# Merged tiles and feed-forward inputs transposed by the loading transfers instead of TensorE, with the stage's jobs reordered

**Trace summary.** The page is one execution under the profiler, slowest core; times in us unless marked ns, Lnnn a source line. Parts: engine busy times, 40 slices in busy tenths (PEclk is TensorE's granted clock), DMA queues, the critical chain, the costliest instruction groups (busy, mean ns, idle before and its releaser), DMA issues.

```text
span 1528.4 us, 29255 instructions; the slowest of 8 cores (1514.9 to 1528.4 us)
## 1 busy us (share of the span) xinstructions
PE 1379.0 (90%) x8944; PEld 761.9 (50%) x8944; DVE 760.4 (50%) x1497; ACT 655.2 (43%) x1286; POOL 588.0 (38%) x814
## 2 busy tenths in 40 slices
PE   2679989998999999996888888979899999999997
PEld 1346656665656565653444544434344444444445
DVE  3477686668675856563474646454213213213202
ACT  2466455655466455543465555544202203203202
POOL 1245556456554654556445354533021020020011
PEclk9789999999999999997999999999999999999998
DMA  8944338034712564388968658699811021020010
GB/s 176 205 106 96 118 60 185 29 105 90 155 62 71 110 163 104 105 145 231 197 108 173 147 127 188 159 166 212 174 56 56 28 70 42 28 83 28 8 69 29
DMA packets 107383, 170.57 MB, mean 112 GB/s; under 512 B 8928, under 2 KB 61152, under 8 KB 107232
## 3 DMA queue, kind: packets, MB, share of 16 engines
q0 software_dynamic: 36496, 62.17, 26.7%
q1 hardware_dynamic: 70736, 106.54, 21.7%
HBM read 183.65 MB, written 47.19 MB: 151 GB/s over the span
## 4 chain that ended last, share of the span: by engine, by line
PE 71%; DMA 9%; issue 7%; DVE 6%; ACT 3%; POOL 3%; DVEq 0%; POOLq 0%; SPq 0%; ACTq 0%
PE ps L699 23%; PE ps L2631 15%; PE ps L2608 13%; PE ps L2020 4%; PE ps L704 3%; PE ps L2046 3%; DMA t<-w_up 3%; DMA t<-xp 2%; DMA t<-w_inh 2%; DMA t<-mscr 2%; PE ps L1999 1%; ACT t L2220 1%; POOL t L2462 1%; PE ps L2084 1%; DVE t L2278 1%
## 5 line engine op out<-in xcount | busy, mean ns | idle before, releaser
L699 PE MATMUL ps<-t 128*128 128x256 bf16 (+1 forms) x2720 | 451.4, 319 | 0.6 <-ACT t L986 0.6
L699 PEld LDWEIGHTS ps<-t 128*128 128x128 bf16 x2720 | 264.3, 99 | 132.6 <-issue 8.4
L1472 POOL TENSOR_SCALAR t<-t 128x1 f32<-128x1 f32 (+1 forms) x140 | 29.8, 213 | 620.5 <-ACT t L2657 391.6
L2608 PE MATMUL ps<-t 128*128 128x512 bf16 (+1 forms) x1280 | 240.1, 351 | 8.6 <-DMA t<-w_up 4.2
L2631 PE MATMUL ps<-t 128*128 128x512 bf16 x1088 | 235.6, 379 | 0.0
L2608 PEld LDWEIGHTS ps<-t 128*128 128x128 bf16 x1280 | 116.3, 99 | 131.3 <-issue 12.2
L2631 PEld LDWEIGHTS ps<-t 128*128 128x128 bf16 x1088 | 106.4, 98 | 128.1
L2666 DVE SCALAR_TENSOR_TENSOR t<-ps,t 128x512 bf16<-128x512 f32 (+1 forms) x160 | 97.2, 611 | 135.6 <-ACT t L2644 135.6
L2644 ACT ACTIVATE t<-ps 128x512 bf16<-128x512 f32 (+1 forms) x160 | 84.8, 533 | 151.7 <-PE ps L2608 143.9
L2020 PE MATMUL ps<-t 128*128 128x512 bf16 x544 | 128.5, 388 | 10.7 <-DVE t L2278 9.0
L2681 DVE SCALAR_TENSOR_TENSOR t<-ps,t 128x1024 f32<-128x1024 f32 x17 | 21.8, 1284 | 224.9 <-POOL t L1474 224.9
(11 more groups left out here) (176 smaller groups left out, 1926.8 us busy)
## 6 DMA issues: line engine op xcount, KB each, us to landing
t<-xp SPq DMA_DIRECT2D x32, 512.0 KB, 8.5
t<-w_inh POOLq DMA_DIRECT2D x8, 2048.0 KB, 20.5
xscr<-t SPq DMA_DIRECT2D x18, 512.0 KB, 6.2
t<-xscr SPq DMA_DIRECT2D x18, 512.0 KB, 3.7
t<-sgla SPq DMA_DIRECT2D x32, 256.0 KB, 14.1
oglas<-t SPq DMA_DIRECT2D x32, 256.0 KB, 2.7
t<-sret SPq DMA_DIRECT2D x32, 256.0 KB, 5.8
orets<-t SPq DMA_DIRECT2D x32, 256.0 KB, 3.6
```

The costliest lines, as they stand in the source:

```text
L699: mm = pe.matmul(out=bank(b)[:, off:off + w], lhsT=m.hT[:, k, c0 + i * 128:c0 + (i + 1) * 128], rhs=sl[:, k, w0:w0 + w], start=(k == 0), s ...
L2608: mm = pe.matmul(out=up_bank(f)[:, 0:128 * T].rearrange("p (i t) -> p i t", i=T), lhsT=w[:, k, (f % 4) * 128:(f % 4) * 128 + 128], rhs=t3. ...
```

**Starting point.**

| what | value |
|---|---|
| median of 3 runs | 1533.46 us (1531.98 to 1559.42) |
| profiled execution | 1529.96 us, span 1528.4 us |
| TensorE busy | 1379.0 us, 90% of the span |
| VectorE, ScalarE, GpSimd busy | 760.4, 655.2, 588.0 us |
| chain that ended last, by engine | TensorE 71%, transfers 9%, issue 7%, VectorE 6% |
| bytes by transfer queues | 170.57 MB, 112 GB/s |
| spans of the 8 cores | 1514.9 to 1528.4 us |

**Computes.**

```python
merged = jax.nn.sigmoid(gate_a) * o_gla + jax.nn.sigmoid(gate_b) * o_ret
m = merged @ w_mix_out
x = x + rmsnorm(m, g_post_mix)
q = rmsnorm(x, g_pre_xa) @ w_xq
p = softmax(q @ mem_k.T / 16)          # 4 heads of 256
x = x + rmsnorm((p @ mem_v) @ w_xo, g_post_xa)
hf = rmsnorm(x, g_pre_ffn)
x = x + rmsnorm(square(relu(hf @ w_up)) @ w_down, g_post_ffn)
```

**Patch.** The merged tiles are no longer transposed on TensorE: the load from `mscr` is a transposing transfer straight into `mT`, which gets three buffers in place of two. The feed-forward input is no longer transposed in the tail either: VectorE scales it and multiplies it by the gain (a row vector now, with its own load), it goes untransposed to `hscr`, and the feed-forward stage's load transposes it. Queries' input, probabilities and keys stay on TensorE. Block 0's feed-forward load may start once the last queries are done, since its buffer and one piece of the down weights have changed places; the down piece now waits for the last values. `COST`, `TAIL`, `KEY` and `MOVED` have new values throughout, so all lists of the tail are ordered anew.

```diff
-    hscr = nc.dram_tensor("hscr", [17, 128, 8, 128], BF16)
+    hscr = nc.dram_tensor("hscr", [17, 128, D], BF16)
...
-        t2.m = [ms([128, D], BF16) for _ in range(2)]
-        t2.mT = [ms([128, 8, 128], BF16) for _ in range(2)]
+        t2.mT = [ms([128, 8, 128], BF16) for _ in range(3)]
...
-        t2.xn = [ms([128, D], BF16) for _ in range(3)]
+        t2.xn = [ms([128, D], BF16) for _ in range(2)]
+        t2.gffn = ms([128, D], F32)
...
-        t2.hf = [ms([128, 8, 128], BF16) for _ in range(2)]
+        t2.hf = [ms([128, D], BF16) for _ in range(2)]
...
-        t3.DN = ms([128, 8, 4, D], BF16)
+        t3.hT = ms([128, 4, 8, 128], BF16)
+        t3.DN = ms([128, 7, 4, D], BF16)
...
-        t3.hT = ms([128, 4, 8, 128], BF16)
+        t3.DN0 = ms([128, 4, D], BF16)
...
-        def merged_t(*t):
-            pe.wait_ge(*ld_m[MT_AT[t] % 2](t))
-            tr8(("m",) + t, lambda c: t2.m[MT_AT[t] % 2][:, c * 128:(c + 1) * 128])
-
         def mo(t, hf):
             if t == (0, 0):
                 pe.wait_ge(*ld_w[2](10))
             if hf == 0:
-                pe.wait_ge(*d_tr("m", *t))
-            out_tile("mo", t, hf, lambda k: t2.mT[MT_AT[t] % 2][:, k, :], 2)
+                pe.wait_ge(*ld_m[MT_AT[t] % 3](t))
+            out_tile("mo", t, hf, lambda k: t2.mT[MT_AT[t] % 3][:, k, :], 2)
...
-        def merged_t(*t):
-            k = ("m",) + t
-            dve.wait_ge(*p_tr(*k))
-            n = MT_AT[t]
+        def ffn_in(t):
+            n = FT.index(t)
+            c = col("f", t) + 1
+            dve.wait_ge(*g_2("x", "f", *t))
+            if n == 0:
+                dve.wait_ge(*ld_t2("ffn"))
             if n >= 2:
-                dve.wait_ge(*p_mm("mo", *MT[n - 2]))
-            dve.tensor_copy(out=t2.mT[n % 2][:].rearrange("p k t -> p (k t)"), in_=bank16(RING_BANK[k])).then_inc(*d_tr.up(*k))
+                dve.wait_ge(*st_h[n % 2](n - 2))
+            dve.scalar_tensor_tensor(out=t2.hf[n % 2][:], in0=xslot("f", t)[:], scalar=rs[:, c:c + 1], in1=t2.gffn[:], op0=ALU.mult, op1=ALU.mult).then_inc(*d_hf.up(*t))
...
-            if n >= 2:
-                sp.wait_ge(*p_tr("m", *MT[n - 2]))
+            if n >= 3:
+                sp.wait_ge(*p_mm("mo", *MT[n - 3]))
...
-            sp.dma_start(out=t2.m[n % 2][:], in_=mscr.ap()[tn(t)]).then_inc(*ld_m[n % 2].dma(t))
+            sp.dma_start_transpose(out=t2.mT[n % 3][:], in_=mscr.ap()[tn(t)]).then_inc(*ld_m[n % 3].dma(t))
...
             elif job[0] == "ldh":
-                sp.wait_ge(*p_pv(3, 7))
-                sp.wait_ge(*p_pv("s", NSB - 1))
+                sp.wait_ge(*p_xq(3, 7))
                 sp.wait_ge(*st_h[0](2))
                 sp.wait_ge(*st_h[1](3))
                 load_hT(sp, 0)
...
         for i in range(ntile(b)):
-            sp.dma_start(out=t3.hT[:, i, :, :], in_=hscr.ap()[4 * b + i]).then_inc(*ld_h.dma(b))
+            sp.dma_start_transpose(out=t3.hT[:, i, :, :], in_=hscr.ap()[4 * b + i]).then_inc(*ld_h.dma(b))
```

More of the change, by code:

```diff
@@ L205 @@
 COST = {
[L206 to L210, removed]
-    "k": 0.5,
[L212 to L216, removed]
+    "slot": 0.7,
+    "h": 0.3,
+    "p": 0.2,
+    "k": 0.5,
+    "pg": 0.9,
+    "mo": 1.85,
+    "xo": 2.15,
+    "moa": 2.75,
+    "xoa": 1.05,
     "xq": 1.1,
[L218 to L221, removed]
+    "xqs": 3.7,
+    "sc": 1.65,
+    "pv": 0.35,
+    "ks": 0.6,
     "vs": 0.2,
-    "up": 2.35,
+    "up": 2.95,
 }
 TAIL = {
[L226 to L232, removed]
+    "late": 1.3,
+    "pitch": 6.0,
+    "p": 3.4,
+    "h": 6.9,
+    "f": 12.5,
+    "pg": 4.6,
+    "pv": 0.9,
 }
 KEY = {
-    "sqo": -0.2,
-    "sqx": 5.6,
+    "sqo": -0.5,
+    "sqx": 5.8,
     "xn": 7.6,
@@ L239 @@
     "ro": 1.1,
[L240 to L253, removed]
+    "add": 4.2,
+    "rx": 7.8,
+    "stx": 7.0,
+    "max": 0.6,
+    "prob": 2.8,
+    "exp": 0.8,
+    "smax": 0.2,
+    "sprob": 1.9,
+    "sexp": 0.4,
+    "so": -1.0,
+    "pg": 2.9,
+    "p": -0.2,
     "h": 0.0,
-    "f": 0.0,
     "k": 0.0,
-    "xq": -1.0,
@@ L258 @@
-    "xqs": 0.5,
+    "xq": 0.0,
+    "xqs": -1.2,
     "pv": 0.2,
[L260 to L302, removed]
+    "up0": -1.3,
+    "up1": -2.9,
+    "slotA": -0.2,
+    "slotD": -5.3,
+    "slotP": -0.2,
+    "zq": 6.4,
+    "first": -11.0,
+    "wxo": 9.4,
+    "up": 9.0,
@@ new lines @@
+    "up_": 21.3,
+    "kvd": 5.1,
+    "kvd2": 2.7,
+    "kv0": -2.5,
+    "dn0": 0.5,
+    "dn1": -0.9,
+    "dn2": 5.8,
+    "dn3": 1.2,
+    "dn4": 20.3,
+    "dn5": 2.5,
+    "dn6": 6.35,
+    "ldm": 0.1,
+    "ldx": 15.0,
+    "unpark": 11.2,
+    "ldx0": 0.6,
+    "ldx1": 2.0,
+    "ldx2": 3.3,
+    "ldx3": 0.8,
+    "sts3": 0.3,
+    "stms": -6.7,
+    "stfin": 4.0,
+    "stm0": 1.7,
+    "stm1": 1.5,
+    "up2": 2.4,
+    "up4": 1.9,
+    "up6": -0.3,
+    "lxs": 1.8,
+    "lx1": 3.2,
+    "gxa": 1.2,
@@ L303 @@
+    "kv1": -5.8,
+    "kv2": 0.7,
+    "lx13": 13.5,
+    "stog": -1.5,
+    "park": 1.3,
+    "xnf": 9.6,
+    "sth": 9.3,
+    "gff": 4.7,
+    "ldh": 0.2,
 }
 MOVED = {
[L305 to L324, removed]
-    ("h", 3, 0): -1,
[L326 to L336, removed]
+    ("moa", 3, 1): -3,
+    ("sc", 2, 1): 1,
+    ("k", 8, 0): -2,
+    ("mo", 2, 1): 5,
+    ("xq", 0, 7): 1,
+    ("xoa", 0, 1): -4,
+    ("xo", 1, 0): -2,
@@ new lines @@
+    ("xo", 0, 0): 2,
+    ("p", 2, 0): -4,
+    ("h", 1, 0): 1,
+    ("vs", 1): -1,
+    ("k", 13, 0): -3,
+    ("xq", 0, 6): 1,
+    ("xq", 2, 0): -1,
+    ("mo", 2, 2): 1,
+    ("k", 4, 0): -2,
+    ("moa", 1, 2): -5,
+    ("pv", 0, 5): 1,
+    ("pv", 0, 0): -1,
+    ("h", 4, 0): 1,
+    ("vs", 11): -2,
+    ("k", 5, 1): 1,
+    ("vs", 8): 1,
+    ("p", 1, 0): 2,
+    ("k", 11, 0): -1,
+    ("k", 2, 1): 2,
+    ("h", 3, 1): 1,
+    ("sc", 1, 2): 1,
+    ("vs", 7): -4,
+    ("moa", 3, 3): -1,
@@ new lines @@
+    ("k", 15, 0): -2,
+    ("k", 0, 0): -1,
+    ("k", 4, 1): 1,
+    ("vs", 5): -4,
+    ("xq", 2, 4): 1,
+    ("h", 3, 0): -1,
+    ("xoa", 1, 0): -2,
+    ("mo", 0, 1): -4,
+    ("xo", 1, 3): 3,
+    ("mo", 4, 0): 2,
+    ("h", 0, 0): -4,
+    ("moa", 4, 0): -1,
+    ("xoa", 1, 3): 1,
+    ("ks", 1): -1,
+    ("xo", 2, 2): 1,
+    ("vs", 4): -3,
+    ("ks", 13): -2,
+    ("h", 1, 3): 3,
+    ("k", 14, 0): 1,
+    ("k", 1, 1): 3,
+    ("k", 1, 0): -5,
+    ("p", 2, 2): -1,
+    ("pg", 2): 2,
@@ L337 @@
+    ("h", 2, 0): 3,
+    ("xq", 1, 6): 1,
+    ("xoa", 0, 3): -1,
+    ("ks", 2): 2,
+    ("xq", 1, 1): -2,
+    ("xqs", 0): 1,
+    ("k", 11, 1): 2,
+    ("xq", 1, 4): 2,
+    ("ks", 15): -2,
+    ("mo", 0, 0): 2,
+    ("xq", 1, 3): 1,
+    ("sc", 0, 0): -2,
+    ("k", -1, 1): -1,
+    ("mo", 3, 1): 2,
+    ("moa", 3, 0): -1,
+    ("p", 0, 0): 3,
+    ("p", 2, 1): -1,
+    ("ks", 5): 3,
+    ("ks", 12): -2,
+    ("mo", 3, 0): 2,
 }
@@ L380, in emit @@
     w_up = din("w_up", [D, 4 * D]); w_dn = din("w_dn", [4 * D, D])
-    gvec = {n: din(n, [1, D]) for n in ("g_mem", "g_pre_mix", "g_post_mix", "g_post_xa", "g_post_ffn")}
-    gvec.update({n: din(n, [128, 8]) for n in ("g_pre_xa", "g_pre_ffn")})
+    gvec = {n: din(n, [1, D]) for n in ("g_mem", "g_pre_mix", "g_post_mix", "g_post_xa", "g_pre_ffn", "g_post_ffn")}
+    gvec["g_pre_xa"] = din("g_pre_xa", [128, 8])
     cd = {k: din("c_" + k, v.shape) for k, v in consts.items()}
@@ L427, in emit @@
     half = sb([128, 4], F32)
-    gcol = {n: sb([128, 8], F32) for n in ("g_pre_xa", "g_pre_ffn")}
+    gcol = sb([128, 8], F32)
     class Mem:
@@ L564, in w_dn_piece @@
     def w_dn_piece(f):
-        return t3.DN[:, (0, 3, 4, 5, 2, 1, 6, 7)[f], :, :]
+        return t3.DN[:, (0, 2, 3, 4, 1, 0, 5, 6)[f], :, :] if f else t3.DN0[:]
     ld_c = sig("ld_const"); ld_cb = sig("ld_constbf"); ld_x = [sig("ld_x%d" % i) for i in range(4)]
@@ L1651, in sp_mixer @@
                 c(m.ind4[:], cd["ind4"].ap())
-                for g in gcol:
-                    c(gcol[g][:], gvec[g].ap())
+                c(gcol[:], gvec["g_pre_xa"].ap())
             if n == 8:
@@ L1727, in ready @@
                 return at[("sc",) + job[1:]] + TAIL["p"]
-            if k in ("h", "f"):
-                return at[({"h": "mo", "f": "xo"}[k],) + job[1:]] + TAIL[k]
+            if k == "h":
+                return at[("mo",) + job[1:]] + TAIL["h"]
             if k == "pg":
@@ L1754, in job @@
             put(*j)
-        job("m", 0, 0)
         job("mo", 0, 0)
         job("k", -1, 0)
-        job("m", 0, 2)
         job("mo", 0, 1)
         job("k", -1, 1)
[L1762 to L1766, removed]
+        for i in range(2, 4):
+            job("mo", 0, i)
         job("mo", 4, 0)
@@ L1775, in _tail @@
                 job("xq", b, c)
-                if b and c % 2:
-                    job("f", b - 1, c // 2)
                 if b == 0 and c == 3:
@@ L1785, in _tail @@
             first = 1 if b == 0 else 0
-            if n:
-                job("m", b + 1, first)
             for i in range(4):
@@ L1791, in _tail @@
                     put("moa", b + 1, i)
-                if i + 1 < n and i + 1 > first:
```

(124 more changed lines are left out.)

20 lines of the change are left out of this document (6 added, 14 removed).

**Effect.** Slower: a run takes 1.9% more time than it did.

| | before | after |
|---|---|---|
| median | 1532.72 us (4 runs, 1531.17 to 1559.42) | 1559.88 us (4 runs, 1558.72 to 1562.99) |
| ratio to before, 95% interval | 1 | 1.0187, 1.0167 to 1.0207 |
| profiled execution, its span | 1529.96 us, 1528.4 us | 1560.12 us, 1558.6 us |
| TensorE busy, matmul instructions | 1379.0 us, 8944 | 1379.2 us, 8672 |
| TensorE busy, mean over the cores whose matmuls are all on record | 1375.0 us | 1373.2 us |

A forecast was written before the change was run, and what follows sets the result against it. The prediction took TensorE as nearly full in the stage after the mixer, about 680 to 1084 us. It summed 15.3 + 3 - 5 = 13 us less than 1533, so 1520 us, range 1497 to 1545.

The forecast's parts named there:

- 34 transposed tiles are 0.45 us each, 15.3 us: TensorE, stage after the mixer: removing 34 of 101 transposed tiles, 0.45 us each, was to save 15.3 us.
- Shorter queues on VectorE and ScalarE give 3 us: VectorE loses 17 copies, ScalarE 17 passes; this was to take some 3 us off TensorE's short waits for them.
- The turned loads cost 5 us: 5 us put back for waits on the first merged tiles and the last piece of the up weights.
- The wait for the last piece of the up weights: TensorE's 4.15 us wait for that load was to grow because TensorE arrives sooner; part of the 5 us put back.
- In the feed-forward stage the loads are hidden: Feed-forward stage: four turned tiles are loaded during a 55 us row of matmuls, so their loading was to be hidden.
- The strongest way to the other side: Turned tiles hold transfer engines several microseconds, weights and caches land late: about 1570 us; slower by over 2% got 0.11.

**Why the prediction was wrong.**

The main cause of the measured outcome is that two costs came with a gain of only 9 us, and that each of the two outweighs it by itself. With the old order and plain loads the kernel took 1522.1 us. The new order alone brought it to 1551 us (30 us), the turned loads alone to 1553.2 us (33 us), and both together to 1559.9 us. They are different waits: against the old order with plain loads, the new order added 29 us of TensorE's waits for VectorE and ScalarE, and the turned loads 28 us of its waits for transfers (means over the cores). And they overlap: with both, the waits for transfers were 8 us, 3 less than with neither. At the head of the stage each alone puts off the first queries' product by 10 and 11 us, and both together by 11. At its end the turned loads of block 0 were issued 45 us before TensorE came to the up rows in the new order, and 17 us before in the old one, so the same issuing was waited for 3.3 us in place of 20.7.

The forecast was 1520 us, range 1497 to 1545; measured were 1559.9 us.

- *34 transposed tiles are 0.45 us each, 15.3 us.* The piece held: in the kernel after, a matmul again follows its eight transposes by 0.44 us (737.07 and 737.51 us), and 272 transposes are gone. The worth of the removal did not follow: with order and transfers held as before it was 9 us.
- *Shorter queues on VectorE and ScalarE give 3 us.* Not shown. ScalarE lost its 17 passes, but VectorE's new pass takes 1.76 us, more than the 1.22 us of the one it replaces and nearly as much as that one and a removed copy of 0.69 us together, so VectorE's busy time went only from 760.4 to 755.8 us.
- *The turned loads cost 5 us.* This is the first step that failed. Their cost in the old order was 33 us, over six times the term, and 8 us on top of the new order, whose waits hid the rest. The wait for the last piece of the up weights, which the term let grow from 4.15 us, vanished. The prediction thought of longer landing and of busy transfer engines. It did not think of the queue: issuing a turned 256 KB load took 1.2 to 15 us on SyncE where a plain one took 0.3, so four in a row, behind other traffic, held that queue for 35 to 39 us. The start of the up rows shows it best with the old order, where four turned loads were issued over 35.15 us and TensorE waited 20.7 us for them; with plain ones the issuing took 3.51 us and the wait 6.1 us.
- *In the feed-forward stage the loads are hidden.* This held for blocks 1 to 4: the up and down rows ran without a wait for them. It said nothing of block 0, whose loads come before that stage; turning the feed-forward loads cost 8 us even in the new order (5 by the mean over the cores).
- *The strongest way to the other side: a turned tile holds the transfer engines for several microseconds, 1570 us.* Nearest to what happened, in its time and in that the loads hold something for microseconds. What was seen held is the issuing queue. Whether the transfer engines were held too was not told apart: the time of issuing itself grew with the traffic.
- *The new order was given no term.* This is the second step that failed, as large as the first. The diff changes most positions of all five lists, and with plain loads that alone cost 30 us. About 11 us of it are the head of the stage (with the head of every list put back alone, the ratio fell from 1.0133 to 1.0063; between 2 and 19 us are possible): VectorE's first pass over an output tile, GpSimd's add of it and the norm factors behind that were moved ahead of the mixer's last jobs, the last merged store came at 713.1 us in place of 705.3 (means over the cores, plain loads), GpSimd's job that needs the finished mixer kept the next norm factors behind it, and TensorE stood still for 12.6 to 14.0 us where it had stood for 6.4 to 8.6. The rest is spread over the stage; in it TensorE waited 11.3 us for ScalarE's normalized tiles in place of 1.7. That this comes from the transposes' nearer placement in TensorE's list is read from the list and was not tried by itself, nor was any other single move.

With the waits went clock: from 700 to 760 us of the slowest core the mean granted clock fell from 0.91 to 0.74. The 8672 matmuls of the kernel after were busy for 1373.2 us, the same number with the old order and plain loads for 1363.6 us (means over the cores whose matmuls are all on record; the slowest core shows 1379.2 and 1362.0), so busy time fell by 2 us in place of 11 although 272 instructions were gone. How much of the 10 us between them is the clock stays open: with the old order and turned loads, where TensorE waited even longer, it was 1360.5 us.

The Trainium skill, page DMA: Bandwidth & Descriptors, section Latency and other measured facts, gives transposing transfers an effective 261 GB/s on one kernel and 350 to 400 when contiguous. By that rate 256 KB would take about 1 us, an estimate from the page, and the turned loads would be hidden. In the feed-forward stage they were hidden, in block 0 they were not. There, in the old order, 37.6 us passed from the first issue of the four until TensorE could start (28 GB/s), and 22.9 us with four plain loads in the same place. The measurement decides. It does not refute the rate itself, since a landing time holds more than the move: in a quiet stage the shortest plain load landed after 2.5 us and the shortest turned one after 3.2. The same page, section Issuing engines are not separate DMA queues, says that transfers from all engines run on the same 16 DMA engines and interleave. The traces do not settle whether that mattered here: with the old order, GpSimd's loads of sample values landed after 10.3 us on average with turned loads on SyncE's queue and after 8.3 with plain ones, but its loads of sample keys after 9.0 and 10.9.

**What to carry to other kernels.**

Price a transposing transfer by what it does to the queue it is issued from, under the traffic of its place, and not by its landing time in a quiet stage: here 1.2 us of issuing when quiet and 15 when not. When a diff also reorders jobs, give the order its own term, and time the new order without the new mechanism and the new mechanism in the old order, since each can hide behind the other. Look first at jobs that are moved ahead of others on an engine that works in turn, and ask what each of them waits for, and what then stands behind it. And do not take the first piece of a chain for its cause: here the chain began with a gain vector's load, and the wait was as long where nothing waited for that load.

**What the runs showed of the hardware.**

- A transposing load of 256 KB in bf16 made 1040 more packets of under 512 bytes than a plain load (44160 less 8800, over 34 loads, same kernel), while the bytes moved stayed the same (171.06 MB).
- The profile's figure of bytes read from HBM seems to leave turned loads out: 184.17 MB with all loads plain, 179.72 with 17 of them turned and 175.26 with 34, which is 256 KB less for each, at the same bytes by the transfer queues.
- Its issue time on SyncE grew with the traffic: 1232 ns at the least, 1532 ns at the median, 14651 ns at the most for the merged tiles of the kernel after:

```profile
L2543 SPq DMA_TRANSPOSE t<-mscr x17: 1232/1532/14651, 666.8 to 947.0; - x17
```

- In a quiet stage turning is nearly free in landing: 4.1 us at the median for the feed-forward tiles, most of which are loaded there, against 3.5 us for the plain loads before.
